# Identity moved to the small parameter transfer, x turned by a product with a scaled identity

**Profile.** How to read it: one execution, slowest core, us unless ns; L and a number is a source line. 1 busy time by engine, 2 the same in 40 slices (tenths; PEclk the granted TensorE clock), 3 DMA queues, 4 the chain that set the end, 5 groups by cost and what they waited for, 6 DMA issues and landing times.

```text
span 1228.1 us, 16576 instructions
## 1 busy us (share of the span) xinstructions
PE 1158.8 (94%) x6852; PEld 497.5 (41%) x6852; DVE 283.1 (23%) x574; ACT 170.9 (14%) x317; POOL 0.2 (0%) x4
## 2 busy tenths in 40 slices
PE   6999998999999999999999999999999999999997
PEld 5888867543333333323333333333333333333234
DVE  2452625331212111211112111111111111111113
ACT  2321424120010000000000000000000000000014
POOL 0000000000000000000000000000000000000000
PEclk9999999989999999999999999999999999999999
DMA  9732023669799999999999999999999999999970
GB/s 381 294 126 82 3 88 111 233 239 393 294 428 430 427 429 428 429 429 429 428 429 429 428 430 427 429 429 428 430 427 429 429 429 429 429 427 429 427 319 34
DMA packets 32223, 434.83 MB, mean 354 GB/s; under 512 B 3968, under 2 KB 4096, under 8 KB 5824
## 3 DMA queue, kind: packets, MB, share of 16 engines
q1 hardware_dynamic: 32192, 434.37, 84.3%
HBM read 433.31 MB, written 1.05 MB: 354 GB/s over the span
## 4 chain that ended last, share of the span: by engine, by line
DMA 48%; PE 33%; ACT 0%; DVE 0%; issue 0%; SPq 0%; DVEq 0%
DMA ring<-in_we 48%; PE PS L815 22%; PE PS L896 2%; PE PS L661 2%; PE PS L775 1%; PE PS L790 1%; PE PS L829 1%; PE PS L711 1%; DMA hT<-in_wproj 0%; PE PS L782 0%; PE PS L859 0%; PE PS L717 0%; PE PS L470 0%; PE PS L839 0%; PE PS L798 0%
## 5 line engine op out<-in xcount | busy, mean ns | idle before, releaser
L815 PE MATMUL PS<-ring,FV 128*64 128x512 f32 x3024 | 678.9, 596 | 42.7 <-DMA ring<-in_we 42.0
L815 PEld LDWEIGHTS PS<-ring,FV 128*64 128x64 f32 x3024 | 207.0, 137 | 481.9 <-issue 391.8
L458 PE MATMUL PS<-hT,ring 128*128 128x256 f32 x416 | 95.6, 388 | 0.8 <-ACT hT L949 0.8
L458 PEld LDWEIGHTS PS<-hT,ring 128*128 128x128 f32 x416 | 79.5, 194 | 13.5 <-ACT hT L949 1.2
L1430 DVE TENSOR_SCALAR rz<-con,lora 64x64 f32<-64x64 f32 x30 | 7.4, 247 | 302.8 <-PE PS L815 302.8
L1509 DVE TENSOR_SCALAR hT<-PS 128x512 f32<-128x512 f32 x32 | 22.1, 692 | 197.7 <-PE PS L815 197.7
L1204 DVE TENSOR_TENSOR FV<-PS,prm 128x512 f32<-128x512 f32 x32 | 22.1, 692 | 184.2 <-PE PS L782 184.2
L1109 ACT ACTIVATE FV<-PS 128x512 f32<-128x512 f32 x32 | 19.1, 597 | 310.4 <-PE PS L859 310.4
L775 PE MATMUL PS<-xq,rz 128*64 128x512 f32 x256 | 62.0, 605 | 0.0
L790 PE MATMUL PS<-B,rz 64*128 64x512 f32 x248 | 61.6, 615 | 0.0
L1107 ACT ACTIVATE hT<-hT 128x512 f32<-128x512 f32 x32 | 20.2, 630 | 267.0 <-DVE hT L1501 267.0
(11 more groups left out here) (260 smaller groups left out, 630.9 us busy)
## 6 DMA issues: line engine op xcount, KB each, us to landing
ring<-in_we SPq DMA_DIRECT2D x189, 2048.0 KB, 23.0
ring<-in_wz SPq DMA_DIRECT2D x7, 2048.0 KB, 21.1
B<-in_we SPq DMA_DIRECT2D x3, 2048.0 KB, 8.0
ring<-in_wo SPq DMA_DIRECT2D x2, 2048.0 KB, 8.2
ring<-in_wgate SPq DMA_DIRECT2D x2, 2048.0 KB, 25.5
con<-in_con SPq DMA_DIRECT2D x1, 1053.0 KB, 7.0
xq<-in_x SPq DMA_DIRECT2D x2, 512.0 KB, 4.5
ring<-in_wz SPq DMA_DIRECT2D x1, 1024.0 KB, 9.4
```

The costliest lines, as they stand in the source:

```text
L458: mm = pe.matmul(bank(z_bank(n), SEQ), w[:, k, at:at + P], hT[:, k, :], **flags)
L815: mm = pe.matmul(PS[64 * h:64 * h + 64, bank_, :], lhs(4 * (q % 2) + k), w[:, k, h, :], start=(first and k == 0), stop=(q % 2 == 1 and k = ...
```

**Starting point.**

| | us |
|---|---|
| median of 3 runs | 1229.69 |
| lowest and highest | 1228.46, 1230.56 |
| the profiled execution | 1229.95 |
| its span | 1228.1 |
| PE busy | 1158.8 (94%) |
| DVE busy | 283.1 (23%) |
| ACT busy | 170.9 (14%) |
| chain that ended last, by engine | DMA 48%, PE 33% |

**Reference program.**

```python
def rmsnorm(x, g):
    xf = x.astype(jnp.float32)
    y = xf * lax.rsqrt(jnp.mean(xf * xf, axis=-1, keepdims=True) + NORM_EPS)
    return (y * g.astype(jnp.float32)).astype(x.dtype)

def reference(x, p, mix_norm, w_in, ...):
    for i in range(DEPTH):
        h = rmsnorm(x, mix_norm[i])
        z = h @ w_in[i]                       # 1024 -> 3848 columns
        ...                                   # FoX attention and RWKV-7 mixing from z, then w_out
        x = x + moe_ffn(rmsnorm(x, moe_norm[i]), ...)
        ...                                   # gated embedding
    return rmsnorm(x, final_norm)
```

**Patch.** The identity moves from con to the end of prm, and prm (128 columns wider than before) is issued between the two halves of x. con is issued behind the second piece of projection weights, and the steps that read it wait for it. VectorE no longer scales x; it scales the identity by rstd (a diagonal matrix of 128 columns, one for each block), and TensorE multiplies x itself by it: x transposed times diag(rstd), as plain matmuls in place of transposes.

```diff
--- before.py
+++ after.py
@@ -66,13 +66,13 @@
     return out, at
 
 
-CONST, NCONST = layout([("ident", P), ("blk", P), ("inclT", CH), ("strictT", CH), ("m0", CH)]
+CONST, NCONST = layout([("blk", P), ("inclT", CH), ("strictT", CH), ("m0", CH)]
                        + [(f"m{k}T", CH) for k in range(6)]
                        + [("eye", CH), ("causal", P), ("reset", SEQ), ("tri", P), ("ones", SEQ),
                           ("iota_s", 2 * SLOTS), ("delta", NHEAD), ("iota_i", IW), ("thr", 1), ("eval", P),
                           ("far", P)])
 PARAM, NPARAM = layout([("mix", KD), ("moe", KD), ("ple", KD), ("mu", N_SHIFT), ("w0", NJ), ("a0", NJ), ("k_k", NJ),
-                        ("k_a", NJ), ("r_k", NJ), ("ln_w", NJ), ("ln_b", NJ), ("qn", 1), ("kn", 1), ("fb", 1)])
+                        ("k_a", NJ), ("r_k", NJ), ("ln_w", NJ), ("ln_b", NJ), ("qn", 1), ("kn", 1), ("fb", 1), ("ident", P)])
 
 
 
@@ -179,6 +179,8 @@
             a = PARAM[name][0] + i
             return prm[:, a:a + 1]
 
+        ident = prm[:, PARAM["ident"][0]:PARAM["ident"][1]]
+
         def flat(i):
             return B[:, PLACE[i], :]
 
@@ -200,7 +202,7 @@
         xs = xq[:, :].rearrange("p (b d) -> p b d", b=TB)
         QT = xq[:, 0:D].rearrange("p (j t) -> p j t", j=NJ)
         KT = xq[:, D:2 * D].rearrange("p (j t) -> p j t", j=NJ)
-        hn = B[:, PLACE[0]:PLACE[0] + 2, :]
+        scale_x = [B[:, PLACE[b], 0:P] for b in range(TB)]
         AR = B[:, PLACE[10]:PLACE[10] + 2, :].rearrange("p a n -> p (a n)").rearrange("p (g s c) -> p g s c", g=16, s=2)
         rzf = rz[:, :, :].rearrange("p a b -> p (a b)")[:, 0:1024]
         att = [a[:, 0:768].rearrange("p (h n) -> p h n", h=2) for a in (rzf, lora)]
@@ -249,6 +251,7 @@
         EF = lora[:, 848:848 + IW]
 
         s_x = [sem(f"x{b}_landed") for b in range(TB)]
+        s_prm = sem("parameters_landed")
         s_in = sem("constants_landed")
         s_aux = sem("small_weights_landed")
         s_slot = [sem(f"slot{i}_landed") for i in range(NSLOT)]
@@ -313,17 +316,17 @@
 
         @block.sync
         def _(sp):
-            for b in range(TB):
-                sp.dma_start(xs[:, b, :], t["x"][:, b * D:(b + 1) * D]).then_inc(s_x[b], 16)
-            sp.dma_start(con[:, :], t["con"]).then_inc(s_in, 16)
-            sp.dma_start(prm[:, :], t["prm"]).then_inc(s_in, 16)
+            sp.dma_start(xs[:, 0, :], t["x"][:, 0:D]).then_inc(s_x[0], 16)
+            sp.dma_start(prm[:, :], t["prm"]).then_inc(s_prm, 16)
+            sp.dma_start(xs[:, 1, :], t["x"][:, D:2 * D]).then_inc(s_x[1], 16)
 
             def piece(n, src, cols):
                 sp.dma_start(ring[:, n % NSLOT, 0:KD * cols], src).then_inc(s_slot[n % NSLOT], 16)
 
             for n in range(NSLOT):
                 piece(n, t[f"wz{n}"], ZP[n][1])
-                if n == 0:
+                if n == 1:
+                    sp.dma_start(con[:, :], t["con"]).then_inc(s_in, 16)
                     sp.dma_start(lora[:, :], t["lora"]).then_inc(s_aux, 16)
                     sp.dma_start(wff[:, :, :], t["wff"].rearrange("p (k n) -> p k n", k=KD)).then_inc(s_aux, 16)
                     sp.dma_start(wr[:, :, :], t["wr"].rearrange("p (k n) -> p k n", k=KD)).then_inc(s_aux, 16)
@@ -421,13 +424,13 @@
             def fin(mm, name):
                 finish(mm, "pe", name)
 
-            ident = c_("ident")
             blk = c_("blk")
-            pe.wait_ge(s_in, 32)
+            pe.wait_ge(s_prm, 16)
             for b in range(TB):
+                pe.wait_ge(s_x[b], 16)
                 pe.wait_ge(s_dve, dve_at[f"hn{b}"])
                 for k in range(KD):
-                    mm = pe.transpose(PS[:, k, b * P:(b + 1) * P], hn[:, b, k * P:(k + 1) * P], ident)
+                    mm = pe.matmul(PS[:, k, b * P:(b + 1) * P], xs[:, b, k * P:(k + 1) * P], scale_x[b], start=True, stop=True)
                     if b == TB - 1:
                         fin(mm, f"hT{k}")
             pe.wait_ge(s_act, act_at[f"hT{KD - 1}"])
@@ -489,6 +492,7 @@
                                lora[:, FOXW + j * P:FOXW + (j + 1) * P], LZ[:, 1, :], start=True, stop=True)
             fin(mm, "g")
             pe.wait_ge(s_dve, dve_at["ksq"])
+            pe.wait_ge(s_in, 16)
             sums(6, b4(7), "ssk")
 
             def per_head(b0, lhs, rhs, n=CH):
@@ -501,7 +505,7 @@
                 return mm
 
             def eye(rows, g):
-                return con[rows, CONST["ident"][0] + rows.start:CONST["ident"][0] + rows.stop]
+                return prm[rows, PARAM["ident"][0] + rows.start:PARAM["ident"][0] + rows.stop]
 
             def blocks(i):
                 return lambda rows, g: b16(i)[rows, g, :]
@@ -943,7 +947,7 @@
                 act.wait_ge(s_act, act_at[f"ssq{b}"])
                 fin(inverse_root(col[:, 4 + b:5 + b], col[:, b:b + 1], eps), f"rstd{b}")
             act.preload_act_table_set("sigmoid_and_others")
-            act.wait_ge(s_in, 32)
+            act.wait_ge(s_prm, 16)
             for k in range(1, KD, 2):
                 pe_done(f"hT{k}")
                 fin(act.activation(hT[:, k, :], bank(k, SEQ), ACT.Copy, scale=p_("mix", k)), f"hT{k}")
@@ -1213,9 +1217,8 @@
             fin(v.memset(S[:, :, :], 0.0), "init")
             for b in range(TB):
                 act_done(f"rstd{b}")
-                v.wait_ge(s_x[b], 16)
-                fin(v.tensor_scalar(hn[:, b, :], xs[:, b, :], col[:, 4 + b:5 + b], None, ALU.mult), f"hn{b}")
-            v.wait_ge(s_in, 32)
+                v.wait_ge(s_prm, 16)
+                fin(v.tensor_scalar(scale_x[b], ident, col[:, 4 + b:5 + b], None, ALU.mult), f"hn{b}")
             for k in range(0, KD, 2):
                 pe_done(f"hT{k}")
                 fin(v.tensor_scalar(hT[:, k, :], bank(k, SEQ), p_("mix", k), None, ALU.mult), f"hT{k}")
@@ -1235,6 +1238,7 @@
             link(ins)
             fin(tt(flat(7), flat(6), flat(6), ALU.mult), "ksq")
             act_done("swaa")
+            v.wait_ge(s_in, 16)
             for j in range(NJ):
                 ins = v.tensor_tensor_scan(b4(8)[:, j, :], c_("reset"), b4(3)[:, j, :], 0.0, ALU.mult, ALU.add)
             link(ins)
@@ -1599,7 +1603,6 @@
 
     p, f = np.arange(P)[:, None], np.arange(P)[None, :]
     s, t = (p % CH), np.arange(CH)[None, :]
-    put("ident", p == f)
     put("blk", p // HD == f // HD)
     put("inclT", s <= t)
     put("strictT", s < t)
@@ -1650,6 +1653,7 @@
                     ("qn", np.tile(a["fox_q_norm"][0], 2)[:, None]), ("kn", np.tile(a["fox_k_norm"][0], 2)[:, None])]:
         prm[:, PARAM[name][0]:PARAM[name][1]] = w
     prm[0:NHEAD, PARAM["fb"][0]] = a["fox_f_bias"][0]
+    prm[:, PARAM["ident"][0]:PARAM["ident"][1]] = np.eye(P)
     w_in = a["w_in"][0]
     host = {"x": chunks(a["x"][0]), "con": constants(np), "prm": prm,
             "lora": np.concatenate([np.concatenate([a["rwkv_w2"][0], a["rwkv_a2"][0]], 0), a["rwkv_g2"][0]], 1),
```

**Forecast.** TensorE was taken to bound the start; starting 3.0 us earlier, with slower turning offset by an earlier full rate, put the first projected block near 16.9 against 19.9: -3.0 us, forecast 1226.9 us, range 1225.4 to 1229.2.

**After the run.** Change in run time: -0.33%.

| | before | after |
|---|---|---|
| median, us | 1229.6 (8 runs) | 1225.2 (8 runs) |
| lowest to highest | 1227.98 to 1230.56 | 1223.99 to 1227.78 |
| the profiled execution | 1229.95, span 1228.1 | 1224.27, span 1222.5 |
| its mean granted clock | 0.995 | 0.999 |

The ratio is 0.9967 (0.9957 to 0.9978): 4.1 us by the ratio, 4.4 by the medians, 5.7 between the two profiled executions. In this document a ratio is always to the kernel before, with its 95% interval behind it.

The account below looks back on a forecast made before the run.

Parts of the forecast that it names:

- sum of 3.0 us: At the start: first projected block near 16.9 us against 19.9, giving -3.0 us for the whole kernel.
- start term: At the kernel's start: TensorE begins at about 6.7 us in place of 9.69, 3.0 us earlier.
- TensorE starts 3.0 us earlier: At the start: without con ahead of the identity and full-width scaling, 1/rms ready at 6.31, TensorE starts at about 6.7.
- A product is two instructions at 0.235 us each at half rate: Turning x at the start: sixteen products are 32 instructions, 7.5 us in place of 3.7 if all run at half rate.
- The rate doubles about 4.5 us after the first product, and transposes don't bring it forward: TensorE at the start: products from 6.7 bring full rate to about 11.2, so the projection starts near 13.4 at full rate.
- The lead reaches the end nearly whole: From first projection to the experts: TensorE hardly stops, so a head start there should reach the end nearly whole.
- A shift of the later clock dip can add or take some tenths: Later in the kernel: a shift of TensorE's clock dip changes the forecast gain by some tenths of a us either way.

**Why the prediction was right, and in what it was not.**

The prediction was 1226.9 us (1225.4 to 1229.2) and faster; before and after measured 1229.6 and 1225.2 us, ratio 0.9967 (0.9957 to 0.9978). The direction was right. The median lies 0.2 us below the range; the ratio, taken from the 1229.69 known at the time, gives 1225.6, just inside.

That a sum of 3.0 us (1226.9 is 2.8 below the 1229.69) came near the measured 4.1 is in part luck: its start term was too large, and the rest of the gain came from a place that it priced at some tenths.

**Main cause.** The gain is made of two parts, and with either taken away most of it is gone. The first is the one predicted: TensorE starts earlier and its clock doubles earlier, so the first projected block is ready 2.40 us sooner. With the loads put back in their old order and the products kept, the ratio was 0.9995 (0.9986 to 1.0005) in place of 0.9967: the lead is worth 3.4 +/- 1.7 us. The second part lies near 247 us, where TensorE waits for a 512 KB transfer behind a stretch of small products. There the two profiles differ by 3.2 us: the transfer landed 5.17 us after its issue in place of 6.03, and the products behind it took 3.06 us in place of 5.40, as the clock, halved from 250.5 to 257.3 us before, stayed whole. A 16 KB fetch of TensorE's instructions used to run inside that transfer; the sixteen products are 32 instructions more than the sixteen transposes and moved it out. With long-met waits that bring the fetch back and cost under 0.1 us up to there, the changed kernel took 1227.46 us in place of 1225.2: 2.3 us by the medians, 2.9 +/- 1.7 by the ratios (0.9991 to 0.9967). The two parts overlap and neither can be called the larger: from the kernel before, each alone gave 1.4 us or less (0.9991 for the lead with the fetch back; 0.9995 and 0.9989 for the fetch outside without the lead).

**Why the clock stayed whole.** The fetch is only half of it. With transposes kept and the fetch moved out by 32 small instructions, the transfer landed at 251.85 us and the clock fell all the same, at 250.8; with products in place of the transposes, the fetch at the same place and a landing at 251.82, it stayed at 1.00. Over ten executions each the mean clock was 0.995 or 0.996 in the first and 0.995 to 0.999 in the second. In the kernel before it fell at 250.5, ahead of the landing at 252.53, so the late landing did not start it. So the traces say that both the fetch outside and the products at the start were needed. What it is about the products, the earlier rise of the clock perhaps, no run separates.

**TensorE starts 3.0 us earlier (predicted at 6.7).** It started at 7.28 in place of 9.69, 2.4 us earlier. ScalarE got the first half of x at 5.04 in place of 4.60, and from 1/rms ready to the first product it took 0.53 us in place of the 0.39 in the sum. The term was 0.6 us too large. What the prediction had left out: the second half of x, now behind the parameters, was taken by ScalarE at 7.1 to 8.8 us in place of 6.3. With transposes kept and only the loads changed, this half came at 8.8, which made the transposes of the second block wait until 11.43, and the kernel gained nothing (ratio 1.0006). The products hide it, as the first eight take until about 11.

**A product is two instructions at 0.235 us each at half rate.** Right: eighteen instructions lie ahead of the first copy, which began at 11.57, 4.29 us after the first product (18 times 0.235 is 4.2), although 0.235 had been worked out from products of 32 columns and these have 128; and all 32 took 5.94 us, against 6.1 predicted. The first projected block then took 3.73 us, not 3.4.

**The rate doubles about 4.5 us after the first product, and transposes don't bring it forward.** Right. It rose between 11 and 12 us in the changed kernel, where six, eight and eleven instructions touched the microseconds from 10, 11 and 12 us. In the kernel before it rose between 18 and 19 (four, five and seven instructions from 17, 18 and 19), where transposes ran from 9.69 and products from 14.15. The Trainium skill ("TensorE: Matmul & The Clock Gate", Part 4) says that a transpose doesn't count as work for the clock in the way a matmul does. The traces agree: six profiles with transposes had the first projected block at 19.7 to 20.5 us, 5.7 to 6.3 after their projection began, four with products 3.7 after. So the longer turning is paid back: the projection started 0.3 us earlier and its first block ended 2.4 us earlier.

**The lead reaches the end nearly whole.** Right between the two profiles: 2.40 us at the first block, 2.42 at 244 us, and nothing lost behind. For ordinary executions two comparisons disagree. The kernel with products but the old loads was 1.9 to 3.2 us slower than the changed one at the same mean clock. But with ten more products in each kernel, which kept the clock whole near 250 us, the medians of the kernel before and the changed one were 1232.8 and 1232.5 us, with about 2 us of doubt either way, although those two profiles were 2.8 us apart. The executions of the kernel before lie in two groups 2.1 us apart, and all three of its profiles were of the upper one. What sets the groups stays open.

**"A shift of the later clock dip can add or take some tenths."** This is the step that failed. The drop had been seen in the page, but was priced as a small accident of timing; in the profiles it and the landing ahead of it came to 3.2 us. Its price could be read from the trace of the kernel before, where four products' instructions of 512 columns took 3.78 us in it and eight of the same width took 3.44 just ahead of it. Ahead of them TensorE ran 32-column products and then waited for the landing of a 512 KB transfer. The Trainium skill ("Runtime: NRT & Kernel Launch", Instruction fetch mechanics) says that the sequencer fetches its program in 16 KiB blocks of 256 instructions through a DMA queue of its own, and that crossing a block is mostly hidden. The trace agrees on the block (one packet of 0.02 MB) and on TensorE, which did not stand still for its instructions. But the packet took 0.86 us of a DMA engine that a transfer being waited for also needed, and the transfer landed 0.4 to 0.9 us later: that part wasn't hidden.

**What to carry to other kernels.**

Adding or removing instructions at the start moves every later instruction fetch of that engine; here 32 instructions moved one by about 10 us, out of a transfer that TensorE waited for. Look for the instruction packets in the DMA view around each wait, and test by padding with instructions that do nothing. Test the other half too: take the lead away and leave the rest. Here each half, taken away, cost about 3 us of a gain of 4.1, and whoever had tested one alone would have credited it with nearly everything. Plain matmuls that turn data early can pay for their doubled instructions by raising the clock sooner (with the old loads the first block came at 20.15 us for 19.97), and they give slack to a late second operand.

**What was not expected of the hardware.**

- One 16 KB instruction packet beside a 512 KB transfer: landing after 5.7 to 6.1 us, against 5.2 to 5.3 without it (ten profiles). Inside a saturated stretch it held its DMA engine for 0.86 us.
- The 98.5 KB of parameters issued between the halves of x made the second half, 512 KB, land 5.5, 6.8, 6.8 and 7.2 us after its issue in four profiles, against 5.0 to 5.3 in its old place.
- TensorE's clock fell from 1.00 to 0.50 although the engine was listed as busy: from 246.7 us it ran only products of 32 columns and four transposes, and the clock fell at 250.5, before the wait. With ten products of 512 columns between them it did not fall. In the changed kernel it did not fall either, on the same small products.
